# Two-layer streaming encoder on eight cores: where norm weights and normed rows lie around the output projections, and when weights are loaded

### Which function is being tuned?

```python
def rmsnorm(x, g):
    y = x * lax.rsqrt(jnp.mean(x * x, axis=-1, keepdims=True) + EPS)
    return y * g
...
# layer 0
hn = rmsnorm(h, g_attn[0])
q, k, v = jnp.split(hn @ w_a_qkv[0], 3, axis=-1)      # rotary on q and k
o = diff_attention(q, k, v, caches)                    # 8 heads
h = h + rmsnorm(o, a_subln) * (1 - lam0) @ w_a_o[0]
h = h + square(relu(rmsnorm(h, g_mlp[0]) @ w1[0])) @ w2[0]
# layer 1
k_sh, v_sh = jnp.split(rmsnorm(h, g_kv) @ w_kv, 2, axis=-1)
q = rmsnorm(h, g_attn[1]) @ w_b_q[0]
o = band_attention(q, k_sh, v_sh, caches, rel_bias)    # 16 heads
h = h + o @ w_b_o[0]
h = h + square(relu(rmsnorm(h, g_mlp[1]) @ w1[1])) @ w2[1]
y = rmsnorm(h, g_final)
```

### Which lines change?

The norm weights get two places: `growa`, over the rotary table and `GS` (free once attention 0 has made its last keys), and `growb`, where `grow` was. `g_mlp[0]` is loaded into `growa` during attention 0, `g_mlp[1]` into `growb` three steps before the end of attention 1, the others during the MLPs. Normed rows get four places, of which the last two lie over the MLP's `RL` and are used only for rows 0 to 11 of each `phase_out`. The load of layer 0's first `W2` waits for eight projected tiles. In attention 1 the right half of `Wo` is loaded 11 steps sooner, the left half one step sooner, and `GS` is loaded and prepared after the queries instead of before them.

```diff
+ROW_SLOT = [0, 1, 2, 3, 0, 1, 2, 3, 0, 1, 2, 3, 0, 1, 0, 1, 0] + [(k + 1) % 2 for k in range(34)] + [0, 1, 2, 3, 0, 1, 2, 3, 0, 1, 2, 3, 0, 1, 0, 1, 0]
+ROW_BACK = [ROW_SLOT[:k].count(ROW_SLOT[k]) for k in range(68)]
...
         def wait_row(e, k):
-            e.wait_ge(row_in[k % 2].sem, 16 * (k // 2 + 1))
-        def dve_row(e, k, t):
-            if k >= 2:
-                wait_row(e, k - 2)
-            e.scalar_tensor_tensor(xn[k % 2][:], h[:, t, :], rstd[:, t:t + 1], grow[:], ALU.mult, ALU.mult).then_inc(*row_done.up())
+            e.wait_ge(row_in[ROW_SLOT[k]].sem, 16 * (ROW_BACK[k] + 1))
+        def dve_row(e, k, t, g):
+            if ROW_BACK[k]:
+                e.wait_ge(row_in[ROW_SLOT[k]].sem, 16 * ROW_BACK[k])
+            e.scalar_tensor_tensor(xn[ROW_SLOT[k]][:], h[:, t, :], rstd[:, t:t + 1], g[:], ALU.mult, ALU.mult).then_inc(*row_done.up())
...
# phase_q1, sync
-                e.wait_ge(row_done.sem, 34)
-                sp_grow(e, g_kv_d)
                 for t in range(NT):
                     e.wait_ge(q_done.sem, q_done.at(8 * min(t // 4 + 1, len(BLOCKS))))
                     sp_row(e, 34 + t, t)
+                e.dma_start(out=GS[:], in_=gstab_d).then_inc(*gs_in.up())
...
# phase_a0, sync
+                    if g == A0_G - 18:
+                        e.wait_ge(vst_done.sem, vst_done.at(72))
+                        e.dma_start(out=growa[:], in_=g_mlp_d[0].partition_broadcast(128)).then_inc(*gwa_in.up())
...
# phase_a1, sync
+                    if g == A1_G - 3:
+                        e.wait_ge(kt_pool.sem, kt_pool.at(16))
+                        e.wait_ge(v_pool.sem, v_pool.at(16))
+                        for i in range(2):
+                            e.wait_ge(kout[i].sem, kout[i].at(8))
+                            e.wait_ge(vout[i].sem, vout[i].at(8))
+                        e.dma_start(out=growb[:], in_=g_mlp_d[1].partition_broadcast(128)).then_inc(*gwb_in.up())
...
# phase_a1, gpsimd
-                    if g == A1_G - 8:
+                    if g == 7 * A1_NS + 2:
                         e.wait_ge(pv_done.sem, pv_done.at(7 * A1_NS))
                         load_half(e, Wo[1], wbo_d, 1)
+                    if g == A1_G - 9:
                         e.wait_ge(unit_done.sem, unit_done.at(72))
                         load_half(e, Wo[0], wbo_d, 0)
...
# phase_out, sync
-                if l == 0:
-                    e.wait_ge(on_done.sem, on_done.at(0))
-                else:
...
-                sp_grow(e, g_mlp_d[l])
                 for t in range(NT):
                     sp_row(e, k0 + t, t)
...
# phase_out, vector
                         if t == 1:
-                            e.wait_ge(gw_in.sem, gw_in.at(1))
+                            e.wait_ge(gwa_in.sem, gwa_in.at(0))
+                            e.wait_ge(gwb_in.sem, gwb_in.at(0))
                             for i in range(4):
                                 e.wait_ge(bt_in[i].sem, bt_in[i].at(0))
                         e.wait_ge(rstd_done.sem, rstd_done.at(t))
-                        dve_row(e, k0 + t - 1, t - 1)
+                        dve_row(e, k0 + t - 1, t - 1, growa if l == 0 else growb)
...
# phase_mlp, scalar
+                wait_row(e, k0 + 10)
+                wait_row(e, k0 + 11)
...
# load_first0, gpsimd
             e.wait_ge(pv_done.sem, pv_done.at(0))
             pool_load_w(e, W1[0], wff1_d[0][:, 0:1024], w1_in[0])
+            e.wait_ge(proj_done.sem, proj_done.at(8))
             pool_load_w(e, W2[0], wff2_d[0][0:1024, :], w2_in[0])
...
-        grow = place("grow", M_4 + 6144, [128, D], F32)
-        xn = places("xn", 2, M_4 + 10240, 2048, [128, D], BF16)
+        growa = place("growa", M_S, [128, D], F32)
+        growb = place("growb", M_4 + 6144, [128, D], F32)
+        xn = places("xn", 2, M_4 + 10240, 2048, [128, D], BF16) + places("xo", 2, M_4, 2048, [128, D], BF16)
```

More of the change, by code:

```diff
@@ L251, in build_nc @@
         eps_set, sq_done, root_done, rstd_done = sig("eps_set"), sig("sq_done"), sig("root_done"), sig("rstd_done")
-        row_done, row_in, gw_in = sig("row_done"), [dsig("row_in0"), dsig("row_in1")], dsig("gw_in")
+        row_done, row_in, gwa_in, gwb_in = sig("row_done"), [dsig("row_in%d" % i) for i in range(4)], dsig("gwa_in"), dsig("gwb_in")
         grow_in, xn_done, xt_done, a_done = dsig("grow_in"), sig("xn_done"), sig("xt_done"), sig("a_done")
@@ L270, in build_nc @@
         diff_done, square_done, sum_done, pow_done = sig("diff_done"), sig("square_done"), sig("sum_done"), sig("pow_done")
-        g_in, g_done = dsig("g_in"), sig("g_done")
+        g_in, g_done, gs_in, gs_done = dsig("g_in"), sig("g_done"), dsig("gs_in"), sig("gs_done")
         ck_in, cv_in = [dsig("ck_in0")], [dsig("cv_in0")]
@@ L300, in wait_row @@
         def wait_row(e, k):
-            e.wait_ge(row_in[k % 2].sem, 16 * (k // 2 + 1))
-        def dve_row(e, k, t):
-            if k >= 2:
-                wait_row(e, k - 2)
-            e.scalar_tensor_tensor(xn[k % 2][:], h[:, t, :], rstd[:, t:t + 1], grow[:], ALU.mult, ALU.mult).then_inc(*row_done.up())
+            e.wait_ge(row_in[ROW_SLOT[k]].sem, 16 * (ROW_BACK[k] + 1))
[3 more added lines that the diff above has]
+            e.scalar_tensor_tensor(xn[ROW_SLOT[k]][:], h[:, t, :], rstd[:, t:t + 1], g[:], ALU.mult, ALU.mult).then_inc(*row_done.up())
         def sp_row(e, k, t):
             e.wait_ge(row_done.sem, k + 1)
-            e.dma_start_transpose(out=A[:, :, t * 128:(t + 1) * 128], in_=xn[k % 2][:]).then_inc(*row_in[k % 2].up())
-        def sp_grow(e, src):
-            e.dma_start(out=grow[:], in_=src.partition_broadcast(128)).then_inc(*gw_in.up())
+            e.dma_start_transpose(out=A[:, :, t * 128:(t + 1) * 128], in_=xn[ROW_SLOT[k]][:]).then_inc(*row_in[ROW_SLOT[k]].up())
         def pool_load_w(e, dst, src2d, into):
@@ L486, in _ @@
                 e.tensor_tensor(G[:], G[:], T16[:].unsqueeze(2).broadcast_to([128, 16, 256]), ALU.subtract).then_inc(*g_done.up())
-                e.tensor_tensor(GS[:], GS[:], T16[:].unsqueeze(2).broadcast_to([128, 16, 32]), ALU.subtract).then_inc(*g_done.up())
+                e.wait_ge(g_done.sem, g_done.at(2))
+                e.tensor_scalar(G[:], G[:], 8.0, 1.0, ALU.mult, ALU.mult).then_inc(*g_done.up())
                 e.wait_ge(g_done.sem, g_done.at(3))
-                e.tensor_scalar(G[:], G[:], 8.0, 1.0, ALU.mult, ALU.mult).then_inc(*g_done.up())
-                e.tensor_scalar(GS[:], GS[:], 8.0, 1.0, ALU.mult, ALU.mult).then_inc(*g_done.up())
-                e.wait_ge(g_done.sem, g_done.at(5))
                 e.memset(G[64:128, :, 0:64], 8 * NEG).then_inc(*g_done.up())
@@ L495, in _ @@
             def _(e):
-                e.wait_ge(gw_in.sem, gw_in.at(1))
+                e.wait_ge(gwa_in.sem, gwa_in.at(0))
                 for t in range(NT):
-                    dve_row(e, 34 + t, t)
+                    dve_row(e, 34 + t, t, growa)
             @block.scalar
@@ L826, in phase_a0, with phase_a1 @@
             next_phase()
-        def phase_a1(block, load_w, load_cache, G, KT, V, PT, W, CK, CV, ON, KST, VST, Wo):
+        def phase_a1(block, load_w, load_cache, G, T16, KT, V, PT, W, CK, CV, ON, KST, VST, Wo):
             def f_bank(n):
@@ L898, in _ @@
                 for g in range(-3, A1_G + 2):
+                    if g == 4:
+                        e.wait_ge(gs_in.sem, gs_in.at(0))
+                        e.wait_ge(g_done.sem, g_done.at(0))
+                        e.tensor_tensor(GS[:], GS[:], T16[:].unsqueeze(2).broadcast_to([128, 16, 32]), ALU.subtract).then_inc(*gs_done.up())
+                        e.wait_ge(gs_done.sem, gs_done.at(1))
+                        e.tensor_scalar(GS[:], GS[:], 8.0, 1.0, ALU.mult, ALU.mult).then_inc(*gs_done.up())
                     for n in A1_UNITS[g]:
@@ L930, in bias @@
                     elif st["kind"] == "new":
+                        e.wait_ge(gs_done.sem, gs_done.at(2))
                         for x in range(4):
@@ L1222, in _ @@
             def _(e):
-                e.wait_ge(row_done.sem, k0 + NT)
-                sp_grow(e, g_attn_d[1] if l == 0 else g_fin_d)
                 if l == 0:
+                    e.wait_ge(on_done.sem, on_done.at(0))
+                    e.dma_start(out=growb[:], in_=g_attn_d[1].partition_broadcast(128)).then_inc(*gwb_in.up())
+                    e.wait_ge(row_done.sem, k0 + NT)
+                    e.dma_start(out=growa[:], in_=g_kv_d.partition_broadcast(128)).then_inc(*gwa_in.up())
                     e.wait_ge(up_done.sem, up_done.at(120))
                     e.dma_start(out=G[:], in_=gtab_d).then_inc(*g_in.up())
-                    e.dma_start(out=GS[:], in_=gstab_d).then_inc(*g_in.up())
                     for t in range(NT):
@@ L1231, in _ @@
                 else:
+                    e.wait_ge(sb_done.sem, sb_done.at(0))
+                    e.dma_start(out=growa[:], in_=g_fin_d.partition_broadcast(128)).then_inc(*gwa_in.up())
                     for t in range(NT):
```

(10 more changed lines are left out.)

### What did one profiled run look like?

How to read it: one execution, slowest core, us unless ns; L and a number is a source line. 1 busy time by engine, 2 the same in 40 slices (tenths; PEclk the granted TensorE clock), 3 DMA queues, 4 the chain that set the end, 5 groups by cost and what they waited for, 6 DMA issues and landing times.

```text
span 2039.5 us, 44123 instructions; the slowest of 8 cores (2013.6 to 2039.5 us)
## 1 busy us (share of the span) xinstructions
PE 1867.9 (92%) x15840; PEld 1041.5 (51%) x15840; DVE 788.9 (39%) x1598; ACT 850.4 (42%) x1267; POOL 690.6 (34%) x975
## 2 busy tenths in 40 slices
PE   3978889998886999999999988999979999999998
PEld 1556666666652444444444445666634444444444
DVE  3944445545534311121113645666644111211134
ACT  2646767667662411112123436666734112111233
POOL 3754445445440332425343400111102335243321
PEclk9989999999998999999999999999979999999999
DMA  8325766565467250503114653465486404012012
GB/s 199 68 48 93 112 110 112 102 110 98 87 118 128 55 83 1 83 1 54 30 51 74 89 104 59 81 90 87 88 128 109 83 1 83 1 29 55 1 73 104
DMA packets 243539, 157.05 MB, mean 77 GB/s; under 512 B 169728, under 2 KB 213248, under 8 KB 241152
## 3 DMA queue, kind: packets, MB, share of 16 engines
q0 software_dynamic: 61104, 75.83, 24.8%
q1 hardware_dynamic: 182224, 78.40, 17.2%
HBM read 166.82 MB, written 31.98 MB: 97 GB/s over the span
## 4 chain that ended last, share of the span: by engine, by line
PE 75%; DMA 7%; issue 3%; ACT 3%; DVE 3%; POOL 1%; SPq 1%; DVEq 0%; ACTq 0%; POOLq 0%
PE pss L1343 23%; PE pso L1325 23%; PE pss L1186 5%; PE pso L800 4%; PE pso L731 4%; PE pss L760 3%; DMA av<-VST 3%; PE pso L1051 3%; PE pso L519 3%; PE pso L1044 3%; PE pss L1098 2%; ACT PT L712 2%; PE pso L1130 1%; DMA A<-xn 1%; ACT PT L996 1%
## 5 line engine op out<-in xcount | busy, mean ns | idle before, releaser
L1246 POOL TENSOR_TENSOR H<-RL 128x512 bf16<-128x512 f32 (+1 forms) x320 | 291.8, 913 | 654.8 <-ACT RL L1269 651.9
L1305 DVE TENSOR_TENSOR h<-pss,h 128x1024 f32<-128x1024 f32 x136 | 166.5, 1224 | 724.9 <-PE pss L1343 724.9
L1269 ACT ACTIVATE RL<-pso 128x512 f32<-128x512 f32 (+1 forms) x320 | 170.2, 533 | 638.6 <-PE pso L1325 626.8
L712 ACT ACTIVATE PT<-pss 128x1024 bf16<-128x1024 f32 (+2 forms) x312 | 287.4, 969 | 41.8 <-PE pss L760 23.4
L1325 PE MATMUL pso<-A,W1a 128*128 128x512 bf16 (+1 forms) x1280 | 238.2, 347 | 4.2 <-DVE h L1194 4.2
L1325 PE MATMUL pso<-A,W1b 128*128 128x512 bf16 (+1 forms) x1280 | 238.9, 347 | 3.2 <-ACT RL L1269 3.2
L1343 PE MATMUL pss<-W2a,H 128*128 128x512 bf16 x1088 | 238.1, 379 | 0.0
L1343 PE MATMUL pss<-W2b,H 128*128 128x512 bf16 x1088 | 237.8, 379 | 0.0
L800 PE MATMUL pso<-Vx,PT 128*128 128x129 bf16 x2176 | 179.3, 226 | 20.6 <-ACT OC L704 19.5
L731 PE MATMUL pso<-W,A 128*128 128x256 bf16 x1088 | 175.5, 282 | 12.7 <-DVE VST L647 10.7
L996 ACT ACTIVATE PT<-pss 128x768 bf16<-128x768 f32 (+2 forms) x184 | 154.8, 866 | 73.1 <-DVE pss L926 28.4
(11 more groups left out here) (139 smaller groups left out, 2092.1 us busy)
## 6 DMA issues: line engine op xcount, KB each, us to landing
h<-x SPq DMA_DIRECT2D x17, 512.0 KB, 14.7
y<-ys SPq DMA_DIRECT2D x17, 512.0 KB, 2.6
CV<-cavx POOLq DMA_DIRECT2D x8, 1032.0 KB, 15.3
ak<-KST SPq DMA_DIRECT2D x64, 128.0 KB, 2.3
av<-VST SPq DMA_DIRECT2D x64, 128.0 KB, 2.5
CK<-cakt POOLq DMA_DIRECT2D x8, 1024.0 KB, 10.6
W1a<-w_ff POOLq DMA_DIRECT2D x16, 512.0 KB, 13.5
W2a<-w_ff POOLq DMA_DIRECT2D x16, 512.0 KB, 19.5
```

Of the source, the lines that this page charges most:

```text
L712: e.activation(out=PT[g % 3][:, :, 0:n], in_=PS_S[g % 2][:, :, 0:n], func=AF.Exp, scale=0.125).then_inc(*exp_done.up())
L1246: e.tensor_tensor(H1[i % 2][:, fc, 0:n], RL[fc % 2][:, 0:n], RL[fc % 2][:, 0:n], ALU.mult).then_inc(*h1_done.up())
L1269: e.activation(out=RL[fc % 2][:, 0:n], in_=obank(fc % 4)[:, 0:n], func=AF.Relu).then_inc(*relu_done.up())
L1305: e.tensor_tensor(h[:, t, :], PS_S[t % 2][:].rearrange("p a n -> p (a n)"), h[:, t, :], ALU.add).then_inc(*h_done.up())
```

### How fast was the old version?

| what | value |
| --- | --- |
| time, median of 3 runs (lowest to highest) | 2153.5 us (2040.0 to 2291.6) |
| the profiled execution's own time | 2041.0 us |
| its span, slowest core (of 2013.6 to 2039.5) | 2039.5 us |
| PE busy | 1867.9 us, 92% |
| DVE busy | 788.9 us, 39% |
| ACT busy | 850.4 us, 42% |
| POOL busy | 690.6 us, 34% |
| chain of waits: PE / DMA / issue / ACT / DVE | 75% / 7% / 3% / 3% / 3% |
| HBM over the span | 97 GB/s |

### Did it help?

The kernel now needs 1.3% less time.

The changed kernel took 2019.4 us (median of 6 runs, 2015.6 to 2023.7). The ratio to the kernel before is 0.9874, 95% interval 0.9853 to 0.9894; of the profiled executions' own times, 2041.0 and 2020.1 us, it is 21 us. Runs of either kernel in which the cores of one die ran at a lower clock are left out of every ratio here, which is why the listed median of before (2153.5 us, 2099.9 with three more runs) is no measure of the gain; cores 0 to 3 were at a lower clock in some profiles of the experiments too, so stages are compared on cores 4 to 7.

What follows compares the result with a forecast made beforehand. The prediction took the kernel as bound by TensorE, busy 1867.9 of 2039.5 us. It took 14 us (layer 0) plus 9 us (layer 1), 23 us, off the profiled 2041.0 us: 2018 us, range 2002 to 2042.

Steps and rivals of the forecast that it cites:

- The sum, 23 us: Both output projections: 14 us off in layer 0 plus 9 us off in layer 1, taken off 2041.0 us.
- the wait for the last transposed attention block: Output projection 0: this wait stays, as the block shares the DMA engines with W1; 3 us left for it.
- Layer 0, 14 us forecast: Output projection 0: TensorE's 17.1 us idle behind norm-weight broadcast and first transposed row goes, except 3 us; 14 us off.
- Layer 1, 9 us forecast: Before output projection 1: of 14.4 us TensorE idle, some 5 us stay for the attention's tail; 9 us go.
- half the bytes: Layer 1's left half of output weights, loaded alone: half of the 18.64 us wait, 9.3 us.
- four places bring nothing in layer 1: Output projection 1: already runs unbroken, TensorE busy 60.17 of 61 us, so four row places gain nothing.
- The way to a slower time: Projection 0: held W2 load collides with later tiles' row transposes, each stretching towards 17 us; the stall returns, 2052 us.

### Why was the prediction right in its mechanism and wrong in its sizes and its base?

The main cause of the gain is that TensorE no longer stops in output projection 0: on the mean of the cores this stage fell from 76.6 to 59.3 us, 17.3 us. VectorE works in program order: while it waits to write a normed row, it adds no projected tile, and with two PSUM places for projected tiles TensorE stops. TensorE's waits for VectorE's addition in this stage of the kernel before (core 5: us in total, times, longest); in the changed kernel there is none:

```profile
PE pss L1186 <- DVE h L1194: 14.6, 2, 7.8
```

With one part of the change taken back at a time, the stage on cores 4 to 7 lost 8.8 us with two places for normed rows instead of four, 4.4 us with the norm weights loaded at its start, and 3.1 us with the load of W2 no longer held until eight tiles are projected, together 16.3 of 17.0 us. The parts are not independent: with the early weights, the hold and the early output weights all taken back the stage lost 9.8 us, and the four places, left in, gave 7.2 us against the kernel before. The second cause is in layer 1: the output weights land earlier, and the idle time ahead of that projection fell from 8.4 to 1.7 us. With these loads moved back it was 10.7 us.

**The sum, 23 us.** The three stages give 17.3 + 6.7 - 1.1 = 22.9 us on the mean of the cores, and the ratio of 0.9874 is some 26 us of the 2041.0 that the prediction counted from. It forecast 2018 us, the chip gave 2019.4. That it is so near is in part chance, since its terms were off in opposite directions. The lines that it read are those of the slowest core, and on that core the same stages gave 19.3 + 9.9 - 2.2 = 27.0 us.

**The steps that failed** are sizes, not the mechanism, and one is the base. In layer 0 the prediction left 3 us of idle time for the wait for the last transposed attention block, which cost TensorE nothing, and put slow matmuls behind each stop at nothing, where they made 3.1 us: 14 us forecast, 17.3 us measured. It put the early load of the norm weights at nothing, which brought a pause of 1.1 us. In layer 1 it took one core's idle time for that of all: 9 us, measured 6.7.

**The base.** The prediction took its 23 us off the profiled execution's 2041.0 us, but gave its result as a time, 2018 us, and never set it beside the listed median of before, 2153.5 us. Against that median 2018 us reads as a gain of 135 us, or 6.3%, which the sum never held and the chip did not show: the fall was 1.26%, interval 1.06 to 1.47%. A forecast of a difference should be stated as one, with its base.

**Layer 0, 14 us forecast, 17.3 us measured.** Undersized. The prediction read 17.1 us of idle time on the slowest core and left 3 us of it for the last transposed attention block. On the mean of the cores TensorE was idle for 14.4 us of the stage before and for 0.1 us after. In the changed kernel VectorE's first row did wait for that block on four of eight cores, 1.0 to 3.0 us, but TensorE did not stop. The other 3.1 us are busy time: TensorE's went from 62.3 to 59.2 us for the same 272 matmuls, because behind a stop they ran slower. Core 5 before, the 4 us behind its stop of 7.8 us and the 4 us after those (PE busy time with matmuls, then the other engines; the third figure from the end is the granted clock):

```profile
639.60:643.60 4.00, 3.93 (x10) 1.49 (x11) 3.66 (x4) 2.62 (x6) 0.00 (x0) 0.51 0.67 130
643.60:647.60 4.00, 4.00 (x20) 1.76 (x18) 2.26 (x4) 1.22 (x2) 0.00 (x0) 1.00 0.34 66
```

The granted clock was 0.51, the 1.2 GHz level, and the median matmul took 634 ns; then it was 1.00, the 2.4 GHz level, and a matmul took 379 ns.

**What the prediction did not have: a pause of 1.1 us ahead of projection 0.** It had no term for loading the norm weights early. On the changed kernel the 512 KB broadcast leaves just ahead of the load of layer 0's output weights. On core 5 the broadcast was issued at 587.3 us, the last of those loads at 592.1 us, and they took up to 15.6 us to land, 607.7 us; the projection began at 608.2, 2.6 us after the attention. On cores 3 and 5 the slowest of these loads took 14.8 to 15.9 us in the four kernels with the early broadcast and 12.2 to 13.6 us in the four without it. On the mean of eight cores the four kernels with it had pauses of 1.3 to 2.3 us, the four without it 0.3 to 0.6 us. So the early load earns 4.4 us and gives a good microsecond back.

**Layer 1, 9 us forecast, 6.7 us measured.** Oversized, because it was read from one core. That core's pause was 11.5 us and fell to 1.6, 9.9 us; on the eight cores it had been 6.3 to 11.5 us. The step in it was right: half the bytes would take some 9.3 us, and the left half landed within 7.3 to 10.8 us on core 5, where it had taken 13.7 to 16.5. That four places bring nothing in layer 1 was right too: with two places the projection took 60.6 us, with four 60.5.

**The way to a slower time** was that the held load of W2 would collide with later rows and stretch their transposes towards 17 us. The collision came, the loss did not. With the hold but only two places, a row sent 2.4 us after the load was issued landed after 14.59 us, and VectorE waited 12.3 us for places in all (core 5). With four places the same collision is in the trace, in the timeline of SyncE's queue and of GpSimd (core 3 of the changed kernel; start, duration of the instructions on the queue):

```profile
632.40 4.67 SPq L315 DMA_TRANSPOSE A<-xn  x2
639.31 9.61 SPq L315 DMA_TRANSPOSE A<-xo  x2
649.00 5.40 SPq L315 DMA_TRANSPOSE A<-xn  x2
```

```profile
636.92 2.87 POOL L320 DMA_DIRECT2D W2a<-w_ff  x4 [25.32 <-PE pss L1196]
```

The queue is held for 9.61 us over a pair that otherwise takes 4.67, and VectorE waits for a place for 0.9 us on this core, 0.5 to 3.0 us on the eight, while TensorE does not stop. The Trainium skill ("DMA: Bandwidth & Descriptors", section "Issuing engines are not separate DMA queues") says that transfers started by different engines run on the same 16 DMA engines and interleave. The trace agrees: the transposes on SyncE's queue slow down, 9.61 us in place of 4.67, when GpSimd's queue starts a load.

What stays open: the slowest core gained 26 us by the ratio and the mean core 22.9 us by its stages, and the loads of layer 1's output weights moved alone gave, from two runs, more than their pause. By the whole times the parts of layer 0 come out larger than by its stage: some 13 us for the places, 10 for the early weights and 5 for the hold, each with an interval of several us, and more in sum than the whole change gave. The two halves of the output weights were not moved one at a time, and the later load of `GS` was not tested alone. How the start of attention 0 differs from core to core (its end lay between 594.2 and 608.4 us in one execution) was not taken apart.

### What carries over to other kernels?

An engine that works in program order passes each wait on to all work behind it: count the places ahead of a slow transfer by how long that transfer lasts beside the loads, not by how long it lasts alone. Moving a load can merely move its collision, and more places absorb it: here the stage took 59.3 us with both, 62.4 with the places and no hold, 68.1 with the hold and two places. A small load put earlier is not free when it stands ahead of a load that the next stage needs: look at what lands last there.

### What did the runs show that was not expected?

A row transpose lands after 3.1 us at the median (both kernels), after 6.60 us beside the load of W1, 14.59 us beside that of W2 and 17.20 us beside both. Two reads of the profile were misleading: a releaser named in the chain can be another transfer that landed within half a microsecond (in the changed kernel's core 0 `B<-ON` at 1474.6 us, where the weights `Wo1l`, by issue and landing, came at 1464.1 + 10.2 = 1474.3), and the slowest core's idle time (11.5 us) overstates the mean of eight cores (8.4 us).
